# The place of the 64 sample rows in the second layer of a two-layer gated encoder on eight cores

**Profiler page.** How to read it: one execution, slowest core, us unless ns; L and a number is a source line. 1 busy time by engine, 2 the same in 40 slices (tenths; PEclk the granted TensorE clock), 3 DMA queues, 4 the chain that set the end, 5 groups by cost and what they waited for, 6 DMA issues and landing times.

```text
span 2241.1 us, 42669 instructions; the slowest of 8 cores (2231.6 to 2241.1 us)
## 1 busy us (share of the span) xinstructions
PE 2137.8 (95%) x14256; PEld 984.5 (44%) x14256; DVE 1392.7 (62%) x2167; ACT 1092.6 (49%) x2007; POOL 874.7 (39%) x1271
## 2 busy tenths in 40 slices
PE   6599999999889999999999999999988999999995
PEld 2244444444434444444444444444444444444442
DVE  2366666676556666667576667656674666676666
ACT  2354545555445454555444455544454544555443
POOL 1234433443423444344344334424440443343344
PEclk9799999999999999999999999999999999999997
DMA  9866455445636655646997443434236444434431
GB/s 160 162 153 146 107 132 134 124 125 138 116 88 153 146 113 126 134 123 144 191 181 172 116 119 106 130 115 134 72 110 120 109 110 116 116 107 134 116 87 68
DMA packets 209447, 283.09 MB, mean 126 GB/s; under 512 B 94224, under 2 KB 162192, under 8 KB 205392
## 3 DMA queue, kind: packets, MB, share of 16 engines
q1 hardware_dynamic: 191920, 229.24, 38.6%
q0 software_dynamic: 17312, 51.12, 14.2%
HBM read 140.20 MB, written 85.54 MB: 101 GB/s over the span
## 4 chain that ended last, share of the span: by engine, by line
PE 90%; SPq 3%; DMA 3%; DVE 2%; issue 1%; POOL 1%; ACT 1%; POOLq 0%; DVEq 0%; ACTq 0%
PE pb L329 47%; PE pb L422 19%; PE pb L362 10%; PE pb L341 10%; SPq L973 3%; PE pb L372 3%; PE pb L406 1%; DMA Sb<-a2T 1%; DMA w_gb<-wb 1%; DVE xres L649 0%; POOL psc L834 0%; POOL yT L874 0%; DVE xres L663 0%; DVE yT L643 0%; DVE csq L753 0%
## 5 line engine op out<-in xcount | busy, mean ns | idle before, releaser
L422 PE MATMUL pb<-w_o,yT 128*128 128x512 bf16 x2080 | 461.6, 383 | 12.6 <-POOL yT L874 10.2
L663 DVE SCALAR_TENSOR_TENSOR xres<-xres,pb 128x512 f32<-128x512 f32 (+1 forms) x260 | 173.1, 684 | 352.3 <-PE pb L422 352.3
L478 ACT ACTIVATE nt_a<-xres 128x512 bf16<-128x512 f32 (+1 forms) x260 | 162.6, 626 | 365.4 <-DVE xres L663 365.4
L422 PEld LDWEIGHTS pb<-w_o,yT 128*128 128x128 bf16 x2080 | 205.2, 99 | 262.9 <-issue 23.2
L832 POOL TENSOR_TENSOR psc<-pst 128x2 f32<-128x2 f32 x130 | 85.7, 659 | 565.8 <-ACT nt_a L478 565.6
L867 POOL TENSOR_TENSOR tT<-tT,tmpa 128x512 f32<-128x512 f32 x128 | 171.3, 1364 | 336.0 <-ACT tmpa L562 336.0
L362 PE MATMUL pb<-Sb,Wst 128*32 128x512 bf16 (+1 forms) x4352 | 236.1, 376 | 37.9 <-DMA Sb<-a2T 37.9
L329 PE MATMUL pb<-xT,w_bg 128*128 128x512 bf16 (+1 forms) x1088 | 234.9, 375 | 17.4 <-DMA w_bg<-wb 17.4
L499 ACT ACTIVATE sgb<-pb 128x512 f32<-128x512 f32 x128 | 76.4, 597 | 358.8 <-PE pb L329 358.8
L649 DVE SCALAR_TENSOR_TENSOR xres<-xres,psc,pg 128x1024 f32<-128x1024 f32 x130 | 167.4, 1288 | 121.2 <-POOL prs L845 119.3
L329 PE MATMUL pb<-xT,w_bv 128*128 128x512 bf16 (+1 forms) x1088 | 230.9, 370 | 8.1 <-DVE cbf L753 7.2
(11 more groups left out here) (102 smaller groups left out, 2680.1 us busy)
## 6 DMA issues: line engine op xcount, KB each, us to landing
Sb<-a2T SPq DMA_DIRECT2D x512, 135.0 KB, 3.4
xres<-xp SPq DMA_DIRECT2D x64, 512.0 KB, 8.5
x1f<-xres SPq DMA_DIRECT2D x64, 512.0 KB, 3.0
xres<-x1f SPq DMA_DIRECT2D x64, 512.0 KB, 7.2
yp<-xres SPq DMA_DIRECT2D x64, 512.0 KB, 2.9
x1b<-xres POOLq DMA_DIRECT2D x64, 256.0 KB, 4.5
xT<-xpT POOLq DMA_DIRECT2D x15, 1024.0 KB, 8.8
w_o<-wb POOLq DMA_DIRECT2D x4, 1024.0 KB, 20.3
```

What stands on the lines that cost most here:

```text
L422: ins = e.matmul(bank(key)[:un.pt, :], lhsT=yT[:, k, 128 * j:128 * j + un.pt], rhs=W["o0" if n2 == 0 else "o1"][:, k, :], start=(k == 0), ...
L478: e.activation(out=junk[:PT, n2, :], in_=xres[j][:PT, 512 * n2:512 * n2 + 512], func=AF.Square, accum_out=pst[:PT, j, 1, n2:n2 + 1]).then_ ...
L663: e.scalar_tensor_tensor(out=xres[j][:PT, 512 * n2:512 * n2 + 512], in0=xres[j][:PT, 512 * n2:512 * n2 + 512], scalar=ALPHA, in1=bank(key) ...
```

**Timings so far.**

- time, median of 3 runs: 2243.24 us (2242.21 to 2508.07)
- profiled execution: its own time: 2242.62 us
- profiled execution: span on the slowest core: 2241.1 us (cores 2231.6 to 2241.1)
- TensorE (PE) busy: 2137.8 us, 95%
- VectorE (DVE) busy: 1392.7 us, 62%
- ScalarE (ACT) busy: 1092.6 us, 49%
- GpSimd (POOL) busy: 874.7 us, 39%
- chain that ended last: PE 90%, SP queue 3%, DMA 3%, DVE 2%, the rest 1% each or less
- mean granted TensorE clock by core: 0.980 to 0.983

**Task.**

```python
def layer(x, conv_hist, ...):                     # D=1024, W_A=W_B=512
    u, v, ga, bv, bg, gb = split(x @ w_in, 6)
    v = layer_norm(gelu(v))
    y_a = gelu(u) * spatial_gating(v, a_ws, a_bias) * silu(ga)
    a = bv * sigmoid(bg)
    c, new_hist = depthwise_causal_conv(conv_hist, a, b_conv_w, b_conv_b)
    y_b = silu(layer_norm(c)) * silu(gb)
    y = concat(y_a, y_b) @ w_out
    return layer_norm(ALPHA * x + y), new_hist, v

for l in range(2):
    xp, hist_p, _ = layer(xp, zero_hist, *params[l])          # 32 x 2048 rows, 4 sequences a core
    xs, hist_s, v_s = layer(xs, cache_conv[l], *params[l])    # 16 x 32 rows, 2 sequences a core
```

**Modification.** In the second layer the sample unit is put behind all 16 tiles, so that it is the last unit of the program; in the first layer it stays between tile 7 and tile 8. As a unit's number no longer tells which unit of the first layer made its rows, the second layer looks that unit up by its tile. The scaling of the last 32 convolution inputs in the program's last unit covers both sample sequences.

```diff
     for l in range(DEPTH):
         for t in range(n_tiles + 1):
-            if t == (n_seq // 2) * tiles_per_seq:
+            if t == ((n_seq // 2) * tiles_per_seq if l == 0 else n_tiles):
                 units.append(Unit(len(units), l, n_tiles, False, True, True, 1, NS, n_tiles * TT,
...
     LU = NU // DEPTH
+    of_tile = {un.tile: un for un in units[:LU]}
...
                 elif un.last:
                     e.wait_ge(s_ev["D"], pb.empty((n, "bv", 3)))
-                    e.tensor_scalar(out=alast[:, :, 0:1, :], in0=alast[:, :, 0:1, :], scalar1=0.5, scalar2=None,
+                    ns = len(un.segs)
+                    e.tensor_scalar(out=alast[:, :, 0:ns, :], in0=alast[:, :, 0:ns, :], scalar1=0.5, scalar2=None,
                                     op0=ALU.mult).then_inc(s_al, 1)
...
         def sp_xT(e, n):
-            un, src = units[n], units[n - LU]
+            un, src = units[n], of_tile[units[n].tile]
...
                 else:
-                    e.wait_ge(s_xst[j], 16 * CH[j][n - LU + 1])
+                    e.wait_ge(s_xst[j], 16 * CH[j][of_tile[un.tile].n + 1])
                     src = x1f[r:r + PT, :]
```

**Effect.** The edit hardly moved the run time (-0.47%).

The changed kernel took 2231.40 us (median of 5, 2230.76 to 2233.20) against 2242.79 us before (median of 5, two more than in the table above), a ratio of 0.9953 with a 95% interval of 0.9938 to 0.9967: 11.4 us by the medians, 7 to 14 us by the interval. The forecast was 2234 us with 2227 to 2242 us as range. (A few executions, 2508.07 us of the kernel before among them, ran on a disturbed die: the 2242.79 us counts that one and would be 2242.50 us without it, while the times of the experiments and all ratios leave such executions out.) The profiled execution took 2231.81 us, its slowest core's span is 2229.4 us, and the eight cores lie between 2217.6 and 2229.4 us.

The account below looks back on a forecast made before the run. The prediction took TensorE to bound the kernel where the change acts. Last gate's end 2166.1 + 43.1 + 6.6 + 16.3 gave a span of 2232.1 us, 9.0 us under before; it forecast 2234 us, range 2227 to 2242 us.

Parts of the forecast that it names:

- The middle gives back 31.8 us, all of it on the chain: Second layer's middle: sample and tile 9 take 97.0 us, an ordinary tile 65.2 us; removing the sample saves 31.8 us.
- The other side, that tile 8 meets the same waits without the sample and only about 20 us come back: Strongest way to end slower: middle returns some 20 us, the end grows by 22.8 us, time about 2246 us.
- The sample's projections fill an idle time of 10.2 us behind the last gate and cost nothing: Behind the last tile's gate, 10.2 us idle until yT is ready; the sample's projections fill it at no cost.
- 43.1 us from the sample's start to its last piece of yT, as in the middle: At the end, the sample's start to its last piece of yT takes 43.1 us, unchanged from the middle.
- 6.6 us for the sample's output projection behind an idle time: At the end, the sample's output projection takes 3.6 us at full clock plus 3.0 us, 6.6 us.
- The 3.0 us added for the idle time: Added to the sample's output projection: behind idle time the last tile's took 16.8 us, one in flow 13.8 us.
- A tail of 16.3 us, kept from the kernel before: From the last matmul to the span's end: eviction, norm and store, 16.3 us, kept unchanged.
- 2166.1: Predicted end of the last tile's gate with the sample gone from the middle, about 2166.1 us instead of 2197.9.

**Why the prediction was right, and which terms were off.**

The main cause of the gain of 11.4 us is that the sample unit costs less at the end than in the stream of tiles. With the sample left out of the second layer the kernel took 2210.28 us; with it in the middle 2243.59 us in the same series of executions, 33.3 us more; with it last 2231.40 us, 21.1 us more. Averaged over the eight cores of the profiled executions, the sample cost 30.4 us in the middle and 19.9 us at the end. It costs less at the end because most of its work there runs beside the last tile's ending: run behind that ending instead, it made the kernel take 2252.97 us.

- *The middle gives back 31.8 us, all of it on the chain.* Right. Left out, the sample gave back 29 to 38 us by the interval of the ratio, and 31.8 us lies in it. The step that carried it was to take the stretch's whole length (97.0 us) less an ordinary tile (65.2), not the sample's matmuls, which are only some 14 us of it: 13.0 us were idle time of TensorE and 4.9 us matmuls at a lower granted clock. Behind the move tile 8 takes 65.23 us with TensorE busy throughout.
- *The other side, that tile 8 meets the same waits without the sample and only about 20 us come back.* It did not happen. The waits came with the sample. Of the 13.0 us idle, 7.0 us lay in its own chain of short steps, and 6.0 us were tile 8's convolution waiting for its inputs, which took 15 us from VectorE to their landing. As read from the trace, the sample's output projection of 3.64 us is too short to cover that, where a tile's takes 13.98 us. With the sample between tiles 11 and 12 instead, the next convolution waited again (4.6 us) and the kernel took 2243.31 us, ratio 0.9998 (0.9987 to 1.0009): the one other place tried among the tiles was no better.
- *The sample's projections fill an idle time of 10.2 us behind the last gate and cost nothing.* Right: the last tile's output projection began 10.6 us behind the gate, where it had begun 10.2 us behind it. By keeping the 43.1 us of the next step as they were, the forecast also took it that the rest of the sample runs beside the last tile's norm, and did not say how much hangs on that. With the sample last, but started behind that norm, the kernel took 2252.97 us: slower than before, ratio 1.0038 (1.0023 to 1.0053).
- *43.1 us from the sample's start to its last piece of yT, as in the middle.* Short by 1.7 us: it took 44.8 us (2165.60 to 2210.36). Inside it the output projection of the tile before took 16.75 us where it had taken 15.29 us in the middle, and the whole difference lies in its first half, 9.86 us at a granted clock of 0.71 against 8.39 us at 0.84: 1.5 of the 1.7 us.
- *6.6 us for the sample's output projection behind an idle time.* Near: 6.3 us, at a granted clock of 0.57. That is the slowest core; over the eight cores it took 5.2 to 6.3 us, so the agreement to 0.3 us is partly luck. (The 3.0 us added for the idle time set a row of the timeline, 16.76, against one of the chain, 13.81; by the timeline alone they are 2.8 us.)
- *A tail of 16.3 us, kept from the kernel before.* This is the mis-sized term: it took 12.5 us (2216.89 to 2229.4), and 12.5 to 12.6 us on every core where it had been 16.2 to 16.3. The tail of before ended a tile of four blocks of 128 rows, and VectorE was still at the norms of earlier blocks when the last matmul ended. So the last eviction (VectorE's reading of the projection's result out of PSUM) came behind the second block's norm and began 1.84 us behind that matmul instead of 0.09 us; and from the start of GpSimd's small sums to that of the last norm it was 4.4 us instead of 2.4, as two of GpSimd's operations ran beside the third block's norm. A unit of one block has neither delay. With VectorE given two multiplications beside the sums, one of the sums took 1.31 us instead of 0.19 and the norm began 1.1 us later, on the same 64 rows and on all eight cores; so it is the work of VectorE beside it and not the number of rows. That run shows the kind of the second delay; the split of the 3.8 us, and the late eviction, are read from the traces.

Put together, the end should have been at 2166.1 + 43.1 + 6.6 + 16.3 = 2232.1 us of the span and was at 2165.6 + 44.8 + 0.3 + 6.3 + 12.5 = 2229.4 (0.3 us is the start of the output projection behind yT). The errors, about -3.8 for the tail, +1.7 for the wait for yT and half a microsecond elsewhere, partly cancel. The slowest cores of the two profiles are different ones, and cores of one execution lie some 10 us apart, so agreement below a few microseconds is partly luck.

On the hold-up, the Trainium skill, page "SBUF — State Buffer", section "SBUF: two separate sides", states that VectorE with two inputs from SBUF and a GpSimd operation that reads SBUF exclude each other for the whole length of an operation. The trace agrees: GpSimd's multiplication on 128x2 numbers took 0.24 us without and 1.29 us with VectorE's norm beside it.

**What to carry to other kernels.**

What a small unit costs inside a stream is the length of its stretch in the chain less an ordinary unit, idle and slower time included; its matmuls alone were 14 of 31.8 us here. In this kernel a unit with a long chain of short steps was cheaper at the end, where TensorE is idle in the last large unit's wait and norm anyway, but only with its front put ahead of them on every engine: run one behind the other, the same place took 2252.97 us instead of 2231.40. Whether another kernel gains must be worked out from its own rows. A tail should be costed from the work that will then be last, not from the tail that was there.

**What was not expected of the hardware.**

A GpSimd operation on two numbers a row can last as long as the VectorE instruction beside it: 0.19 us alone, 1.31 us when it was issued 0.13 us before one 1.21 us multiplication ended and the next followed at once; it ended only with the second (2220.42 and 2220.38). In the tail of the kernel before, two such operations were held up in the same way (1.08 and 1.27 us), on the path to the end.

TensorE's granted clock was 0.50, its lower level of 1.2 GHz, in a stretch of 11.4 us at the end where it worked for only 0.8 us, and 0.57 over the sample's output projection behind it: 16 matmuls took 6.27 us there (5.2 to 6.3 us over the eight cores) and 3.64 us in the stream of tiles.
